# Grouped-query attention in a two-layer decoder trunk: both heads of a pair scored in alternating row halves, values alternating between two pairs of banks

### Which function is being tuned?

```
z  = rmsnorm(x) @ w_in -> q (8 heads x 64), k, v (2 kv heads x 64 each), u (512), gate logits (2048)
attn: causal window, query t reads keys s with 0 <= t-s <= 128; scores q.k/8 - slope*(t-s);
      softmax with one learned sink logit per head in the denominator
ssm : diagonal complex state space scan over u (32 groups, 64 states), gelu, sigmoid GLU
mixed = sigmoid(g_attn)*(attn @ w_attn_o) + sigmoid(g_ssm)*(ssm @ w_ssm_o);  x += mixed @ w_out
x += relu(rmsnorm(x) @ w_up)^2 @ w_down
```

### Which lines change?

- `scores(b, u)`: one call now makes half of the key tiles for both heads of a pair. Unit 2i has the key tiles 0 and 2, unit 2i+1 the tiles 1, 3 and the carried one from the block before. Head e of the pair goes to bank 2 + e, and the two heads alternate matmul by matmul, so neighbours use opposite halves of the array's rows.
- `mask`: the same 128x1024 elements per unit, with the tables of both heads of the pair, each repeated over two tiles.
- `values(b, l, u)`: one call multiplies the unit's tiles for both heads; a pair's sum in a bank opens in its even unit and closes in its odd one. Banks of pair i are 4 and 5 for even i and 6 and 7 for odd i (`value_bank`), except in block (0, 0), where they stay 4 and 5. `denominators` and `attn` read the same banks.
- `ssm_x(b, 2)` moves from behind head 2 to before the last `stat`, its copy on ACT from behind exps(4) to behind exps(1) (not in (0, 0)); `ssm_y(0)` moves from behind gate group 0 to behind group 1, `ssm_y(1)` from group 1 to group 2 (not in (0, 0)).
- `attn_sample`: the loops over the two kv heads move inside the loop over the 16 sequences, so that neighbours alternate between row halves (scores) or between column halves (values and sums).

```diff
--- before.py
+++ after.py
@@ -253,6 +253,11 @@
 
 BANK = bank_table()
 UNIT_BANKS = (0, 1, 4, 5)
+
+
+def value_bank(l, b, i):
+
+    return 4 if l == 0 and b == 0 else 4 + 2 * (i % 2)
 
 
 def sum_banks(blk):
@@ -740,45 +745,51 @@
                 occ[6] = (hs_step, 8 * n.up("samples"))
                 occ[7] = (y1_done, n.up("y1"))
 
-            def scores(b, h, qk_base):
-                i, rows = h // 2, slice(64 * (h % 2), 64 * (h % 2) + 64)
+            def scores(b, u, qk_base):
+                i, part = u // 2, u % 2
                 ns = len(subs_of(b))
                 w.wait_ge(qk_done, qk_base + ns * (i + 2))
                 w.wait_ge(carried, 2 * n.at("blk") + 2)
                 claim(2)
                 claim(3)
-                Sv = PSUM[:, 2:4, :].rearrange("p a (t c) -> p (a t) c", t=2)
-                keys, qs = KT[rows, 128:640], R2[rows, i, 0:512]
-                for t in range(3):
-                    pe.matmul(Sv[:, t, :], lhsT=keys[:, 128 * t:128 * t + 128], rhs=qs[:, 128 * t:128 * t + 256], start=True, stop=True)
-                pe.matmul(Sv[:, 3, 0:128], lhsT=keys[:, 384:512], rhs=qs[:, 384:512], start=True, stop=True)
-                pe.matmul(Sv[:, 3, 128:256], lhsT=KT[rows, 0:128], rhs=qs[:, 0:128], start=True, stop=True).then_inc(s_done, 1)
+                tiles = ((0, 128, 0, 256), (256, 384, 256, 256)) if part == 0 else ((0, 256, 128, 256), (256, 512, 384, 128), (384, 0, 0, 128))
+                for to, key, q, wd in tiles:
+                    for e in range(2):
+                        rows = slice(64 * e, 64 * e + 64)
+                        mm = pe.matmul(PSUM[:, 2 + e, to:to + wd], lhsT=KT[rows, key:key + 128], rhs=R2[rows, i, q:q + wd], start=True, stop=True)
+                mm.then_inc(s_done, 1)
                 occ[2] = occ[3] = (exp_done, n.up("exp"))
 
-            def values(h):
-                hp_ = h % 2
-                bank = 4 + hp_
+            def values(b, l, u):
+                part = u % 2
                 w.wait_ge(eb_done, n.up("eb"))
                 w.wait_ge(v_out, n.at("v"))
                 w.wait_ge(pool_up, 2 * (n.at("blk") // 4 + 1))
-                claim(bank)
-                out, Pt = PSUM[:, bank, :], PT[:, hp_, 0:1024].rearrange("p (t c) -> p t c", t=4)
-                for t in (0, 2, 1):
-                    pe.matmul(out[:, 128 * t:128 * t + 256], lhsT=VTO[:, 1 + t, hp_, :], rhs=Pt[:, t, :], start=(t == 0), stop=False)
-                pe.matmul(out[:, 384:512], lhsT=VTO[:, 4, hp_, :], rhs=Pt[:, 3, 0:128], start=False, stop=False)
-                pe.matmul(out[:, 0:128], lhsT=VTO[:, 0, hp_, :], rhs=Pt[:, 3, 128:256], start=False, stop=True).then_inc(pv_done, 1)
-                occ[bank] = (at_done, n.up("at"))
+                for e in range(2):
+                    bank = value_bank(l, b, u // 2) + e
+                    out, Pt = PSUM[:, bank, :], PT[:, part, 512 * e:512 * e + 512]
+                    if part == 0:
+                        claim(bank)
+                        pe.matmul(out[:, 0:256], lhsT=VTO[:, 1, e, :], rhs=Pt[:, 0:256], start=True, stop=False)
+                        mm = pe.matmul(out[:, 256:512], lhsT=VTO[:, 3, e, :], rhs=Pt[:, 256:512], start=False, stop=False)
+                    else:
+                        pe.matmul(out[:, 128:384], lhsT=VTO[:, 2, e, :], rhs=Pt[:, 0:256], start=False, stop=False)
+                        pe.matmul(out[:, 384:512], lhsT=VTO[:, 4, e, :], rhs=Pt[:, 256:384], start=False, stop=False)
+                        mm = pe.matmul(out[:, 0:128], lhsT=VTO[:, 0, e, :], rhs=Pt[:, 384:512], start=False, stop=True)
+                        occ[bank] = (at_done, n.up("at"))
+                mm.then_inc(pv_done, 1)
 
             def attn_sample(l):
                 CKT = take()[:, :].rearrange("p (s j) -> p s j", s=16)
                 CV = take()[:, :].rearrange("p (s j) -> p s j", s=16)
                 claim(2)
                 claim(3)
-                for kv in range(2):
-                    rows = slice(kv * 64, (kv + 1) * 64)
-                    for sl in range(16):
+                halves = [(kv, slice(kv * 64, (kv + 1) * 64)) for kv in range(2)]
+                for sl in range(16):
+                    for kv, rows in halves:
                         pe.matmul(PSUM[:, 2 + kv, sl:256:16], lhsT=CKT[rows, sl, :], rhs=R2[rows, :, 512 + sl:576:16],
                                   start=True, stop=True)
+                for kv, rows in halves:
                     mm = pe.matmul(PSUM[0:64, 2 + kv, 256:512], lhsT=KT[rows, 128 + 512:128 + 576], rhs=R2[rows, :, 512:576],
                                    start=True, stop=True)
                 mm.then_inc(sc_done, 1)
@@ -867,14 +878,16 @@
                     claim(bank)
                     group(PSUM[0:64, bank, 0:128], [(XN[:, k, 512:576], Wkv[:, k, 128:256]) for k in range(8)])
                     occ[bank] = (v_out, n.up("v"))
+                first = b == 0 and l == 0
+                if not first:
+                    ssm_x(b, 2)
                 stat(len(units) - 1)
-                first = b == 0 and l == 0
 
                 Wo = None
                 scores(b, 0, qk_base)
                 scores(b, 1, qk_base)
                 for h in range(8):
-                    values(h)
+                    values(b, l, h)
                     if h + 2 < 8:
                         scores(b, h + 2, qk_base)
                     if b > 0:
@@ -883,8 +896,6 @@
                         if h % 2 == 0:
                             Wo = weights(8)
                         dense((b - 1, "out", h, 0), [(cols(Wo, h, k, 2), GA[:, k, 0:512]) for k in range(8)], 512, "res", res_done)
-                    if h == 2 and not first:
-                        ssm_x(b, 2)
                     if first and h < 4:
                         for piece in (2 * h, 2 * h + 1):
                             square_sums(piece, subs_of(1), [0])
@@ -907,11 +918,11 @@
                         square_sums(i, subs_of(b + 2), sum_banks(b + 2))
                     else:
                         square_sums(i, subs_of(b - 2), [5])
-                    if i == 0:
+                    if i == (0 if first else 1):
                         ssm_y(0)
                     if first and i == 2:
                         ssm_x(b, 2)
-                    if i == (3 if first else 1):
+                    if i == (3 if first else 2):
                         ssm_y(1)
                     if i == (5 if first else 4):
                         ssm_x(b, 3)
@@ -1216,8 +1227,8 @@
                         w.wait_ge(qk_done, n.at("rsq"))
                     LD = RSq[i % 2]
                     c = P_ESX + 4 * l + i
-                    act.activation(out=LD[0:64, :], in_=PSUM[64:128, 4, :], func=AF.Ln, bias=par[64:128, c:c + 1])
-                    act.activation(out=LD[64:128, :], in_=PSUM[0:64, 5, :], func=AF.Ln, bias=par[0:64, c:c + 1]).then_inc(den_ln, 1)
+                    act.activation(out=LD[0:64, :], in_=PSUM[64:128, value_bank(l, b, i), :], func=AF.Ln, bias=par[64:128, c:c + 1])
+                    act.activation(out=LD[64:128, :], in_=PSUM[0:64, value_bank(l, b, i) + 1, :], func=AF.Ln, bias=par[0:64, c:c + 1]).then_inc(den_ln, 1)
                     w.wait_ge(den_ln, n.up("den"))
                     act.activation(out=LD[:, :], in_=LD[:, :], func=AF.Exp, scale=-1.0).then_inc(den_done, 1)
 
@@ -1225,7 +1236,7 @@
                     exps(h)
                     if h >= 2 and h % 2 == 0:
                         denominators(h // 2 - 1)
-                    if h == 4 and not first:
+                    if h == 1 and not first:
                         states(g, 2)
                     if first and h == 1:
                         w.wait_ge(x_in[1], 16)
@@ -1766,13 +1777,14 @@
 
                 def mask(h):
                     w.wait_ge(exp_done, 8 * g + h + 1)
-                    pv = PT[:, h % 2, 0:1024].rearrange("p (t c) -> p t c", t=4)
-                    tt(pv, pv, bc_mid(EB[:, h, :], 4), ALU.mult).then_inc(eb_done, 1)
+                    pv = PT[:, h % 2, 0:1024].rearrange("p (e t c) -> p e t c", e=2, t=2)
+                    pair = EB[:, h - h % 2:h - h % 2 + 2, :].unsqueeze(2).to_broadcast([128, 2, 2, 256])
+                    tt(pv, pv, pair, ALU.mult).then_inc(eb_done, 1)
 
                 def attn(i):
                     w.wait_ge(den_done, 4 * g + i + 1)
-                    tt(R2[0:64, i, 0:512], PSUM[0:64, 4, :], RSq[i % 2][0:64, :], ALU.mult).then_inc(at_done, 1)
-                    tt(R2[64:128, i, 0:512], PSUM[64:128, 5, :], RSq[i % 2][64:128, :], ALU.mult).then_inc(at_done, 1)
+                    tt(R2[0:64, i, 0:512], PSUM[0:64, value_bank(l, b, i), :], RSq[i % 2][0:64, :], ALU.mult).then_inc(at_done, 1)
+                    tt(R2[64:128, i, 0:512], PSUM[64:128, value_bank(l, b, i) + 1, :], RSq[i % 2][64:128, :], ALU.mult).then_inc(at_done, 1)
 
                 def residual(bb, i):
                     for si, (o, wd) in enumerate(subs_of(bb)):
```

### Where does the old version spend its time?

One profiled execution on the slowest core, in us unless ns is written; L12 is line 12 of the kernel. 1 busy time (PEld: TensorE's weight loads), 2 busy tenths in 40 slices (PEclk: granted clock), 3 DMA queues, 4 the chain that ended last, 5 costly groups with the idle time before them and its releaser, 6 DMA issues.

```text
span 2036.2 us, 33442 instructions; the slowest of 8 cores (2027.5 to 2036.2 us)
## 1 busy us (share of the span) xinstructions
PE 1802.7 (89%) x10717; PEld 1015.1 (50%) x10878; DVE 1183.1 (58%) x2256; ACT 720.8 (35%) x1226; POOL 619.0 (30%) x841
## 2 busy tenths in 40 slices
PE   4566898888889999999997888888888999999998
PEld 1432444445655555565544444444466555555554
DVE  6474766855676557634454858585576734434444
ACT  6452545544431221213225454553544211111111
...
DMA packets 83463, 187.38 MB, mean 92 GB/s; under 512 B 32608, under 2 KB 35808, under 8 KB 83232
## 3 DMA queue, kind: packets, MB, share of 16 engines
...
## 4 chain that ended last, share of the span: by engine, by line
PE 71%; DVE 11%; issue 7%; ACT 6%; POOL 2%; DMA 2%; SPq 1%; DVEq 0%; ACTq 0%; POOLq 0%
PE PS L653 63%; DVE a_Ma L1417 1%; PE PS L663 1%; PE PS L767 1%; PE PS L689 1%; DVE a_GA L1417 1%; ACT a_Xc L1053 1%; DVE a_R L1417 1%; DVE XN L1420 1%; ACT a_RSq L1220 1%; DMA a_UP<-a_R 1%; ACT a_RSq L1219 1%; DVE a_Mb L1417 1%; DVE a_Xc L1629 1%; DVE H L1417 1%
## 5 line engine op out<-in xcount | busy, mean ns | idle before, releaser
L1417 DVE TENSOR_TENSOR X<-X,PS 128x512 f32<-128x512 f32 (+2 forms) x720 | 425.8, 594 | 473.9 <-PE PS L653 463.5
L653 PE MATMUL PS<-XN,wr 128*128 128x512 bf16 (+3 forms) x3485 | 636.6, 336 | 42.9 <-DVE XN L1420 14.7
L653 PEld LDWEIGHTS PS<-XN,wr 128*128 128x128 bf16 x3536 | 347.7, 99 | 288.3 <-issue 52.6
L653 PE MATMUL PS<-b_H,wr 128*128 128x512 bf16 (+1 forms) x2514 | 467.6, 342 | 10.4 <-DVE X L1417 7.8
L2098 POOL TENSOR_TENSOR b_H<-b_R 128x512 bf16<-128x512 bf16 (+1 forms) x320 | 295.5, 924 | 559.3 <-ACT b_R L1354 550.6
L1354 ACT ACTIVATE b_R<-PS 128x512 bf16<-128x512 f32 (+1 forms) x320 | 167.2, 523 | 736.0 <-PE PS L653 726.3
L653 PEld LDWEIGHTS PS<-b_H,wr 128*128 128x128 bf16 x2560 | 247.7, 98 | 219.7 <-issue 10.6
L2013 POOL DMA_DIRECT2D wr<-wab x154 | 82.7, 539 | 526.4 <-PE PS L653 339.8
L653 PE MATMUL PS<-b_XN,wr 128*128 128x512 bf16 x1006 | 223.5, 379 | 0.9
L653 PEld LDWEIGHTS PS<-b_XN,wr 128*128 128x128 bf16 x1024 | 100.2, 98 | 117.2
L653 PE MATMUL PS<-a_GA,wr 128*128 128x512 bf16 (+2 forms) x624 | 128.6, 357 | 5.9 <-DVE a_GA L1417 3.3
...
## 6 DMA issues: line engine op xcount, KB each, us to landing
...
```

Of the source, the lines that this page charges most:

```text
L653: mm = pe.matmul(out, lhsT=lh, rhs=rh, start=(i == 0), stop=(i == m))
L1417: return dve.tensor_tensor(out=out, in0=a, in1=b, op=o)
```

### What were the times without the change?

| | us |
|---|---|
| median of 3 runs (2031.76 to 2042.91) | 2034.52 |
| the profiled execution's own time | 2037.39 |
| its span, slowest core (2027.5 to 2036.2 over the cores) | 2036.2 |
| PE busy | 1802.7 |
| DVE busy | 1183.1 |
| ACT busy | 720.8 |
| POOL busy | 619.0 |

### Did it help?

The edit saved 0.75% of the run time.

| | before | changed |
|---|---|---|
| median, 14 executions each | 2040.38 us | 2024.80 us |
| ratio, 95% interval | | 0.9925 [0.9902, 0.9948] |
| ratio, timed again on another chip (`change_again`) | | 0.9956 [0.9938, 0.9973] |
| span of the profiled execution | 2036.2 us | 2020.8 us |

The account below looks back on a forecast made before the run. PE holds 71% of the chain; values, denominators, normalise, values set the pairs. Savings 10.6 (b = 1, 2) + 8.2 (b = 3) + 0.9 + 0.3 = 20 us off 2037.4 give 2017.4, stated as 2017.0; range 2007 to 2031.

Parts of the forecast that it names:

- Two pairs of banks: Head loop: values of pair i+1 no longer wait for the normalising of pair i; a pair 6.15 us against 7.0.
- Scores in half the time: Head loop: alternating row halves overlap, a unit of scores takes 0.32 us instead of 0.54; the pair is then 5.93 us.
- Rival 1: Scores and sample's values: the halves don't overlap, only the banks help; 10 us gained, 2027 us; chance 0.14.
- The exp bound as next wait: Head loop: PE waits for ACT's exp 0.4 to 0.9 us once a pair, instead of for DVE's normalise.
- The loop of b = 3: Head loop of the two blocks b = 3: the same loop as in b = 1, 2 brings 3.3 us.
- The sample's values: Sample's attention, b = 3: neighbours in different column halves save 1.7 us of 4.57, bounds 0 and 2.3.
- The gate stage: Blocks b = 1, 2: DVE's first GELU input 6.5 us after the last values instead of 5.3; net loss 0.65 us.
- Rival 2: Gate stage: DVE loses the whole 1.95 us of the shifted ssm_y in each of seven blocks; 2029 us; chance 0.13.
- The rest of the span: Everything outside the head loops and gate stages: forecast at 0.3 us less than before.
- the clock: Head of (0, 2), an unknown on top: one projection more or fewer at half clock in six blocks, 10.4 us either way.
- The reason given for the later place: Gate stage: ssm_y(0) and (1) stand one gate group (1.95 us) later because bank 6 must first be read.

Follow-up runs that it names:

- values_two_banks: Changed kernel with the values of every pair in banks 4 and 5, all else kept; median 2045.43 us, ratio to the kernel before 1.0044.
- heads_new_banks: Changed kernel with scores, masks and values one head at a time as before, new banks kept; median 2034.84 us, ratio to the kernel before 0.9983.
- y_gate_0_1: Changed kernel with ssm_y(0) and ssm_y(1) back behind gate groups 0 and 1, new banks kept; median 2008.18 us, ratio to the kernel before 0.9877.

### Why was the prediction right, and where it was not?

- *Two pairs of banks.* Right, and the heart of the change: pairs 5.93 us apart, 6.83 without them. `values_two_banks` costs some 19 us.
- *Scores in half the time.* Right: 0.33 us for 0.32. Once a pair it counts, 0.2 us (6.13 against 5.93), 5.9 us in all (`heads_new_banks`). Rival 1's 10 us came close in kind: with all banks but no overlap the kernel keeps about 5 us of gain. That the alternation makes the overlap was wrong for the scores; the grouping of both heads in a unit does.
- *The exp bound as next wait.* Right: 0.66 to 0.71 us once a pair.
- *The loop of b = 3.* I used 3.3 us, it gave 4.56 (3.99 over eight cores). I did not work that block out by itself.
- *The sample's values.* Right to 0.2 us: 1.9 saved where I took 1.7.
- *The gate stage: the step that failed.* "I take back 0.65", 1.2 us lost less 0.56 regained. The 0.56 was right. The 1.2, for which the prediction has no working, was 2.4 (7.71 less 5.3): the whole gate group of 1.95 us, and the 0.68 us that group 1 waits for DVE's addition to X, a wait that `ssm_y(0)` in front of the group had covered, less 0.46 that PE stood behind group 0 for the normalise in the kernel before and no longer does; some 0.2 us are smaller gaps. I had given DVE slack ahead of its GELU input that it did not have: the row a_Y of the earlier trace rows shows no idle time ahead of it. So 1.81 us net a block. Rival 2 named the mechanism and its 1.95 us, and I gave it 0.13.
- *The rest of the span.* I had nothing there, and 3.2 us were lost. Over eight cores the rest is 1672.8 us before, 1676.5 and 1678.5 in the two profiles of the changed kernel, 1670.5 and 1670.9 in those of `y_gate_0_1`: the loss of 4 to 6 us came with the late steps and went with them. The stretches from the first multiply to the next block's values grew by 2.9, 3.2 and 2.0 us in (0, 2), (1, 1) and (1, 2). A large part is the clock, one stage behind the place where the prediction looked for it. These are the 16 matmuls of u in (0, 1), before and changed, with their rows of the busy table:

```profile
287.77 3.61 PE L653 MATMUL PS<-XN,wr 128*128 128x512 bf16 x16 [2.07 <-DVE a_GA L1417]
...
287.77:291.22 3.45, 3.45 (x17) 1.55 (x17) 1.64 (x3) 0.60 (x1) 0.00 (x0) 1.00 0.38 135
```
```profile
281.33 5.30 PE L658 MATMUL PS<-XN,wr 128*128 128x512 bf16 x16 [2.07 <-DVE a_GA L1428]
...
281.33:286.47 5.14, 5.14 (x17) 2.00 (x18) 1.65 (x3) 0.60 (x1) 0.00 (x0) 0.67 0.25 88
```

  They take 1.69 us more at a granted clock of 0.67 instead of 1.00. Counted over the blocks (0, 1) and (1, 1) and all eight cores, they take longer in 31 of 32 cases in the changed kernel's two profiles, in none of 16 before, and in 10 of 32 in the two of `y_gate_0_1`. Ahead of them PE stands 3.6 us in four waits for DVE's multiplies (0.37, 0.85, 0.32, 2.07) where it stood 2.6 in three (0.21, 0.32, 2.07). The longer wait is not the whole cause: `heads_new_banks` has the same 3.6 us and the longer matmuls in 4 of 16 cases only. With the blocks (0, 2) and (1, 2), where some cores show the same, I put the clock at 4.3 and 5.5 us in the two profiles (an estimate from these durations), against 3.7 and 5.7 lost. What `y_gate_0_1` gains here beyond the kernel before stays open.
- *The reason given for the later place.* I wrote "because bank 6 must first be read" and took it as given. The trace of the kernel before had rows to doubt it, PE's and DVE's in (0, 2), which I had not put side by side:

```profile
370.63 1.89 PE L653 MATMUL PS<-XN,wr 128*128 128x512 bf16 x8
```
```profile
371.42 1.41 DVE L1417 TENSOR_TENSOR a_R<-PS,a_RSq 64x512 bf16<-64x512 f32 x2 [1.04 <-ACT a_RSq L1222]
```

  DVE's two multiplies of pair 3 start at 371.42 and take 1.41 us, so the first, which in the new banks frees bank 6, ends near 372.1, and gate group 0 (370.63, 1.72 us) ends at 372.35.
- *The number, and luck.* The sum was 20 us from the profiled execution; by the core mean 10.6 to 12 came, little more than half. That 2024.8 lies only 8 us above the forecast is in part luck. The loops gave 1 to 3 us more than forecast, which hid some of the 8 us that the gate stages and the rest took beyond it. And the forecast lies only 17.5 us under the median then known, the sum having been taken from an execution 2.9 us above it. Two of the first timing's executions of the kernel before took 2050 us; without them I estimate its ratio at 0.994 from the listed times, nearer that of `change_again`.
